# Scores and maxima of the next step ahead of this step's division, in three attentions

**Profiler page.** How to read it: one execution, slowest core, us unless ns; L and a number is a source line. 1 busy time by engine, 2 the same in 40 slices (tenths; PEclk the granted TensorE clock), 3 DMA queues, 4 the chain that set the end, 5 groups by cost and what they waited for, 6 DMA issues and landing times.

```text
span 1391.1 us, 15218 instructions
## 1 busy us (share of the span) xinstructions
PE 993.2 (71%) x6623; PEld 511.7 (37%) x6623; DVE 408.8 (29%) x966; ACT 239.8 (17%) x483; POOL 81.8 (6%) x74
## 2 busy tenths in 40 slices
PE   4998987666675665756656566656556789899987
PEld 3865842212121111111111111111111588799875
DVE  4756421011011100101011010110101467785584
ACT  3534210000000000000000000000000355543452
POOL 1300000000020000000000000000000053200020
PEclk9999899789787888788788877887877798999998
DMA  9996789999999999999999999999999451144311
GB/s 399 380 371 235 325 354 429 427 428 427 428 426 428 429 428 428 425 429 428 428 428 427 427 428 428 427 428 429 425 428 429 183 220 62 61 182 175 133 57 46
DMA packets 34771, 482.47 MB, mean 347 GB/s; under 512 B 3854, under 2 KB 3856, under 8 KB 5520
## 3 DMA queue, kind: packets, MB, share of 16 engines
q1 hardware_dynamic: 34240, 479.92, 82.4%
q10 hardware_dynamic: 288, 1.05, 0.2%
q0 software_dynamic: 176, 0.53, 0.1%
HBM read 480.43 MB, written 1.05 MB: 346 GB/s over the span
## 4 chain that ended last, share of the span: by engine, by line
DMA 57%; PE 32%; DVE 5%; ACT 3%; issue 1%; POOL 1%; SPq 0%; POOLq 0%; DVEq 0%; ACTq 0%
DMA ring<-in_t_w 53%; PE PS L502 7%; PE PS L490 6%; PE PS L1000 5%; PE PS L1046 3%; DMA ring<-in_t_e_a 2%; DMA ring<-in_t_mod 2%; ACT S L615 2%; PE PS L681 1%; PE PS L479 1%; PE PS L799 1%; PE PS L777 1%; PE PS L582 1%; POOL RR L460 1%; DVE S L596 1%
## 5 line engine op out<-in xcount | busy, mean ns | idle before, releaser
L1000 PE MATMUL PS<-ring,S 128*32 128x512 f32 x2016 | 317.0, 761 | 216.8 <-DMA ring<-in_t_w 214.3
L1046 PE MATMUL PS<-ring,S 128*32 128x512 f32 x1008 | 171.8, 816 | 103.3 <-DMA ring<-in_t_w 94.4
L1000 PEld LDWEIGHTS PS<-ring,S 128*32 128x32 f32 x2016 | 61.9, 125 | 449.6 <-DMA ring<-in_t_w 334.4
L508 DVE COPY S<-PS 128x512 f32<-128x512 f32 (+2 forms) x47 | 32.1, 683 | 310.3 <-PE PS L1046 291.3
L502 PE MATMUL PS<-SR,RR 128*128 128x256 f32 x736 | 117.4, 285 | 1.2 <-DVE ab L1432 0.9
L1046 PEld LDWEIGHTS PS<-ring,S 128*32 128x32 f32 x1008 | 33.7, 131 | 224.3 <-DMA ring<-in_t_w 147.5
L502 PEld LDWEIGHTS PS<-SR,RR 128*128 128x128 f32 x736 | 103.7, 189 | 2.5 <-DVE ab L1432 1.2
L454 ACT ACTIVATE RR<-ring 128x1024 fp32r<-128x1024 f32 (+3 forms) x95 | 89.5, 1005 | 38.4 <-DMA ring<-in_t_e_a 18.0
L1548 DVE TENSOR_SCALAR S<-PS,KC 128x256 f32<-128x256 f32 x16 | 7.7, 484 | 280.4 <-PE PS L1030 280.4
L510 ACT ACTIVATE S<-PS 128x512 f32<-128x512 f32 (+2 forms) x50 | 27.9, 568 | 343.1 <-PE PS L479 338.2
L460 DVE TENSOR_TENSOR RR<-ring,RR 128x1024 fp32r<-128x1024 f32 (+2 forms) x76 | 84.2, 1155 | 8.5 <-ACT RR L454 8.5
(11 more groups left out here) (311 smaller groups left out, 962.2 us busy)
## 6 DMA issues: line engine op xcount, KB each, us to landing
ring<-in_t_w SPq DMA_DIRECT2D x189, 2048.0 KB, 31.3
ring<-in_t_mod SPq DMA_DIRECT2D x12, 2048.0 KB, 13.0
ring<-in_t_out SPq DMA_DIRECT2D x6, 2048.0 KB, 8.0
S<-in_t_w SPq DMA_DIRECT2D x3, 2048.0 KB, 12.1
ring<-in_t_e_g SPq DMA_DIRECT2D x2, 2048.0 KB, 7.8
ring<-in_t_o_q SPq DMA_DIRECT2D x2, 2048.0 KB, 8.0
ring<-in_t_o_k SPq DMA_DIRECT2D x2, 2048.0 KB, 8.8
ring<-in_t_o_v SPq DMA_DIRECT2D x2, 2048.0 KB, 8.4
```

The lines of the kernel that those rows point to most:

```text
L508: lane.e.tensor_copy(dst, src).then_inc(*lane.mark(out_of(key), *names))
L1000: m = pe.e.matmul(PS[32 * j:32 * j + 32, b, :], expert_rows(2 * k + kk, e_, e_ + 1), place[name, e_, k][:, kk, 512 * j:512 * j + 512], sta ...
L1046: m = pe.e.matmul(PS[q:q + 32, b, :], HT[e_ % 2][:, 128 * s + 32 * j:128 * s + 32 * j + 32], place["w2", e_, j][:, s, 512 * dh:512 * dh + ...
```

**Starting point.**

| what | before |
|---|---|
| median of 3 runs | 1392.32 us (1392.32 to 1393.35) |
| the profiled execution's own time, its span | 1392.85 us, 1391.1 us |
| TensorE (PE) busy | 993.2 us, 71% |
| VectorE (DVE) busy | 408.8 us, 29% |
| ScalarE (ACT) busy | 239.8 us, 17% |
| chain that ended last | DMA 57%, PE 32%, DVE 5%, ACT 3% |
| idle times of PE in the first attention, 95 to 141 us | 1.45, 2.65, 0.64, 2.01, 0.17, 0.93 us |
| in the even attention, 1156 to 1205 us | 0.62, 1.95, 1.40, 1.64, 1.02, 1.97 us |
| in the odd attention, 1310 to 1361 us | 1.69, 2.66, 2.12, 1.22, 1.97 us |

**Computes.**

```python
# first block: 8 query heads, 2 key/value heads, 512 keys; then an expert-choice FFN (16 experts)
s = jnp.einsum('bqkgd,bskd->bkgqs', qb, k).astype(jnp.float32) * scale
p = jax.nn.softmax(s, axis=-1).astype(v.dtype)
return jnp.einsum('bkgqs,bskd->bqkgd', p, v)
...
# second block, even layer: 8 heads of causal latent attention (width 96) and
# 8 heads of sliding-window attention with ALiBi and a sink in the denominator
o_mla = causal_block_attention(qm, km, v_m)
o_swa = sliding_window_sink_attention(q_s, k_s, v_s, sinks, slopes)
return x + (o * jax.nn.silu(gate)) @ w_out
...
# second block, odd layer: 16 heads, causal, with cumulated forget gates in the logits
o = causal_block_attention(q, k, v, log_cum=log_cum)
return x + (o.reshape(B, S, FOX_WIDTH) * jax.nn.silu(gate)) @ w_out
```

**Modification.** In each of the three attentions, the parts of step n+1 that come first (scores on TensorE, maxima on VectorE, exponents on ScalarE) are listed one iteration earlier than before. A prologue does them for step 0; the iteration n then has, on TensorE: transposes of n-1, scores of n+1, a turn of side work, the values of n-1, a second turn. On VectorE: copy out n-1, maxima of n+1, turn, division of n, turn. On ScalarE: copy out n-1, exponents of n+1, turns. The number of instructions is the same. The even attention in full, the other two alike:

```diff
 # pe_program, even
-        for n in range(len(A2) + 1):
+        def scores_even(n):
             if n < len(A2):
                 ...
-            turn(side)
+
+        scores_even(0)
+        for n in range(len(A2) + 1):
             if n:
                 for r in range(2):
                     pe.wait_ge(("e", "p", n - 1, r))
                     transposes(pe, ("e", "t", n - 1, r), ALL6,
                                [A2_PB[(2 * (n - 1) + r) % 4][:, 128 * s:128 * s + 128] for s in range(4)])
+            scores_even(n + 1)
             turn(side)
             if n:
                 ...values_flipped(...)
+            turn(side)
         rest(side)
 # dve_program, even
-        for n in range(len(A2) + 1):
-            gate_finish(dve, "e", late)
+        def largest_even(n):
             if n < len(A2):
                 ...
+
+        largest_even(0)
+        for n in range(len(A2) + 1):
+            gate_finish(dve, "e", late)
+            if n:
+                turned_out(dve, "e", n - 1, 1, A2_PT, 2)
+            largest_even(n + 1)
             turn(side)
             ended = A2[n - 2] if n >= 2 and A2[n - 2]["last"] else None
             if ended:
                 gated(dve, None, "e", ended, OT, ("product",))
-            if n:
-                turned_out(dve, "e", n - 1, 1, A2_PT, 2)
             if n < len(A2):
                 for r in range(2):
                     divide(...)
 # act_program, even
-        for n in range(len(A2) + 1):
+        def exponents_even(n):
             if n < len(A2):
                 ...
+
+        exponents_even(0)
+        for n in range(len(A2) + 1):
             if n:
                 turned_out(act, "e", n - 1, 0, A2_PT, 2)
+            exponents_even(n + 1)
             if n >= 2 and A2[n - 2]["last"]:
                 gated(None, act, "e", A2[n - 2], OT, ("high",))
             turn(side)
             turn(side)
```

More of the change, by code:

```diff
@@ L886, in beside, with scores @@
                 yield
+        def scores(n):
+            i, hn = A1[n]
+            for g in range(2):
+                banks.take((1, "s", n, g), ALL6)
+            for g in range(2):
+                pe.wait_ge(banks.was[1, "s", n, g])
+            pe.wait_ge(out_of(("QT", 0)), out_of(("QT", 1)), out_of("KT"))
+            for g in range(2):
+                pe.e.matmul(PS[:, banks.of[1, "s", n, g], :], QT[64 * g:64 * g + 64, i, 128 * hn:128 * hn + 128],
+                            KT[64 * g:64 * g + 64, :], start=True, stop=True).then_inc(*pe.mark((1, "s", n, g)))
         side = beside()
+        scores(0)
         for n in range(9):
[L890 to L899, removed]
-            turn(side)
             if n:
@@ L905, in pe_program @@
                                [PB[(2 * (n - 1) + g) % 4][:, 128 * s:128 * s + 128] for s in range(4)])
+            if n + 1 < 8:
+                scores(n + 1)
             turn(side)
+            if n == 0:
+                turn(side)
             if n and n % 2 == 0:
@@ L1201, in pe_program, with scores_odd @@
         pe.wait_ge(*[out_of((nm, n2)) for nm in ("q0", "q1", "k0", "k1") for n2 in range(2)], out_of("flT"), "kq")
-        for n in range(len(A3) + 1):
+        def scores_odd(n):
             if n < len(A3):
@@ L1216, in pe_program @@
                         score_mark(pe, m, "o", n, r, hh == len(step["heads"][0]) - 1)
-            turn(side)
+        scores_odd(0)
+        for n in range(len(A3) + 1):
             if n:
@@ L1222, in pe_program @@
                                [A3_PB[(2 * (n - 1) + r) % 4][:, 128 * s:128 * s + 128] for s in range(4)])
+            scores_odd(n + 1)
             turn(side)
@@ L1442, in dve_program, with maxima @@
         side = beside()
-        for n in range(9):
+        def maxima(n):
+            i, hn = A1[n]
+            for g in range(2):
+                idx = 8 * i + 4 * g + hn
+                c = slice(idx, idx + 1)
+                dve.wait_ge((1, "s", n, g))
+                dve.settle(dve.e.tensor_reduce(mx1[:, c], PS[:, banks.of[1, "s", n, g], :], AX.X, ALU.max))
+                dve.e.tensor_scalar(nm1[:, c], mx1[:, c], -0.125, None, ALU.mult).then_inc(*dve.mark((1, "nm", n, g)))
+        maxima(0)
+        for n in range(9):
+            if n:
+                probabilities_out(dve, n - 1, 1)
+            if n + 1 < 8:
+                maxima(n + 1)
+            turn(side)
             if n < 8:
                 i, hn = A1[n]
[L1446 to L1452, removed]
-            if n:
-                probabilities_out(dve, n - 1, 1)
-            if n < 8:
                 for g in range(2):
@@ L1779, in dve_program, with largest_odd @@
         dve.wait_ge(out_of("cumulated"))
-        for n in range(len(A3) + 1):
-            gate_finish(dve, "o", late)
+        def largest_odd(n):
             if n < len(A3):
@@ L1787, in dve_program @@
                             lambda h: cmask[:, 256 - nk:256], 0.125, shift=fl[:, step["i"], hs[0]:hs[-1] + 1:2])
+        largest_odd(0)
+        for n in range(len(A3) + 1):
+            gate_finish(dve, "o", late)
+            if n:
+                turned_out(dve, "o", n - 1, 1, A3_PT, 2)
+            largest_odd(n + 1)
             turn(side)
@@ L1791, in dve_program @@
                 gated(dve, None, "o", ended, OT3, ("product",))
-            if n:
-                turned_out(dve, "o", n - 1, 1, A3_PT, 2)
             if n < len(A3):
@@ L1928, in act_program, with exponents_mix @@
         act.wait_ge(out_of(("QT", 0)), out_of(("QT", 1)), out_of("KT"), "kr")
-        for n in range(9):
+        def exponents_mix(n):
             if n < 8:
@@ L1938, in act_program @@
                         *act.mark((1, "e", n, g), out_of((1, "s", n, g))))
-            turn(side)
+        exponents_mix(0)
+        for n in range(9):
             if n:
                 probabilities_out(act, n - 1, 0)
+            exponents_mix(n + 1)
+            turn(side)
             turn(side)
@@ L2106, in act_program, with exponents_odd @@
             turn(side)
-        for n in range(len(A3) + 1):
+        def exponents_odd(n):
             if n < len(A3):
@@ L2110, in act_program @@
                     exponents(act, "o", A3[n], n, r, A3_PB[(2 * n + r) % 4], nm4, sm4, columns(A3[n], r, 16))
+        exponents_odd(0)
+        for n in range(len(A3) + 1):
             if n:
                 turned_out(act, "o", n - 1, 0, A3_PT, 2)
+            exponents_odd(n + 1)
             if n >= 2 and A3[n - 2]["last"]:
```

**Effect.** The kernel needs nearly the same time, 0.25% less.

| what | before | after |
|---|---|---|
| median of 22 runs each | 1392.01 us (1389.49 to 1395.04) | 1388.29 us (1381.14 to 1396.52) |
| ratio | | 0.9975, 95% interval 0.9964 to 0.9985 |
| the profiled execution's own time, its span | 1392.85, 1391.1 us | 1388.27, 1386.5 us |
| PE busy | 993.2 us | 995.2 us |
| even loop, first scores to end of last values product | 48.83 us | 50.51 us |

The kernel got faster by 0.25% (3.5 us by the ratio, 3.7 us by the medians), where 12 us were forecast; and in the profiled executions the loops of the two layers that should have brought 9.5 us of it take longer. The runs after also spread more widely (15 us instead of 6).

A forecast was written before the change was run, and what follows sets the result against it. TensorE was taken to be held in all three attentions by the values product's wait for ScalarE's copy. Savings of 4.5 + 5 + 2.5 = 12 us from 1392.3 gave 1380.3 us, 8 times in 10 between 1372 and 1389.

The forecast's parts named there:

- First attention, 3 us saved and 2.5 us of it handed on: First attention: of 7.9 us idle 3 us saved, VectorE becoming the limit; 2.5 counted, as unused DMA share absorbs earlier experts.
- The values products wait for ScalarE's copy: All three attentions: TensorE idles 1.40 to 2.66 us before the values product; ScalarE's next exponents, 2.08 us, precede its copy.
- Of 8.6 us idle I keep some 2.2 at the start and 2 at the end: Even attention: 2.2 us idle stays before the first transposes for less filler, 2 at the end; about 4.5 us saved.
- the odd layer likewise: Odd attention: 9.7 us idle, treated like the even one; 5 us saved.
- A step of the even layer takes TensorE 6.4 us: Even attention: scores 1.7, transposes 0.9, values 1.0, gates 2.9 us, where products were 8.36 us apart; VectorE's loop fits below.
- No work is added.: All three attentions: the change only turns the order round, copy first and exponents after, without adding work.
- The other side: Maxima wait for scores behind transposes, division behind maxima: some 18 steps each 0.3 us longer, 1397 us; slower chance 0.06.

**Why the prediction was wrong.**

The forecast was 1380.3 us, from savings of 4.5 us in the even layer, 5 us in the odd layer and 2.5 us that the first attention hands on. Measured were 1388.29 us, 3.7 us below before.

**Main cause.** The gain comes from the first attention (with its new order alone the kernel took 1389.78 us against 1391.87 us, ratio 0.9982, interval 0.9971 to 0.9994), while the two layers gain nothing (changed alone: ratio 1.0008, interval 0.9998 to 1.0018). They gain nothing because the waits moved instead of vanishing, and because the clock fell behind them. At the head of each loop VectorE does the maxima of two steps before its first division, and TensorE has two pieces of side work there, one fewer than before. TensorE then stands idle for 3.64 + 0.54 us in the even and 2.22 + 0.34 us in the odd layer. Further on it waits 1.75 and 2.74 us more ahead of transposes, in steps in which GpSimd splits weights. Behind the even head its granted clock falls to 0.50; in the odd loop it is 0.66 from 1314 to 1319 us, behind the head, and again from 1344 to 1349 us, behind a wait of 1.79 us.

Two experiments show the parts. With two more pieces of side work in step 0, and nothing else changed, the kernel took 1383.05 us, ratio 0.9941, and the two loops together 93.1 instead of 101.1 us. With GpSimd's splits held back until the last division, the later waits were gone and the loops took 92.6 us; this is one execution, and 3.9 of its 8.5 us are TensorE's time for the same matmuls, since the clock did not fall in its odd loop.

Step by step:

- *First attention, 3 us saved and 2.5 us of it handed on.* Right in size: -2.5 us when changed alone, with an interval of 0.8 to 4.0 us. TensorE's idle time there fell from 7.9 to 5.0 us, and VectorE took over as the limit, as said: the transposes now wait for its division (2.58 and 1.62 us). An earlier start arrives in full: from the experts' start to the landing of the even layer's weights it is 907.1 to 907.9 us in eight executions whose starts differ by 5.6 us. That the DMA engines' unused share is the reason was not tested.
- *The values products wait for ScalarE's copy, because the next exponents stand ahead of it; the change removes that wait.* The wait vanished as forecast. But its deeper cause was missed. The exponents were late because the maxima were, and the maxima were late because one instruction of 0.17 us was held for up to 2.3 us while GpSimd split weights. In the chain that ended last in the kernel before, this instruction stands with 2.29 us directly ahead of the 2.08 us of exponents that the prediction blamed. With these splits held back the kernel before lost nearly all those waits in the old order too (even layer: 1.40 and 1.64 us to nothing; odd layer: 2.66 and 2.12 us to 0 and 0.21 us), in the one execution taken. In the new order the same hold lies ahead of the division, and came back as 0.34 and 1.41 us (even) and 0.95 and 1.79 us (odd) ahead of the transposes. With the splits held back these four were gone.
- *"Of 8.6 us idle I keep some 2.2 at the start and 2 at the end"; the odd layer likewise.* This is the step that failed. The end was right, 1.96 us. The start was 4.18 us in the even layer, since the division of step 0 comes only behind the maxima of step 1: first transposes 8.7 us behind the first scores instead of 7.4. In the odd layer start and end together were as forecast, 4.5 us. But the middle kept 1.75 us (even) and 2.74 us (odd), which the sum had at zero. Idle time fell by 0.7 and 2.4 us, not by 4.5 and 5.
- *A step of the even layer takes TensorE 6.4 us, and VectorE's part of a step fits below it.* Near: the four terms given add up to 6.5, and at the full clock and without idle time two values products followed each other after 6.7 us. Around a held instruction it was 7.6 us.
- *"No work is added."* True of instructions, not of time: the same matmuls took 85.60 us of PE in the two loops instead of 80.56, at a granted clock of 0.93 instead of 0.97 and 0.96. These 5.0 us were in no term of the sum, and they alone outweigh the 3.1 us of idle time saved. With the two layers changed alone it was 84.86 us, 4.3 us more. Part of this is chance: behind the same waits at the head of the odd loop the clock fell in two executions and stayed in a third.
- *The other side, 0.3 us more per step since the division stands behind the maxima.* Its mechanism is part of what happened, but in step 0 and in the steps with a GpSimd split, not in every step. It is no argument for the reverse order: with the division ahead of the maxima in all steps the kernel took 1400.41 us, ratio 1.0056, since the exponents, and ScalarE's half of the gated output behind them, then came too late.

One caution about the profiled pair. Its spans differ by 4.6 us, but the pieces are 3.45 us up to the landing of the even layer's weights (first attention and router), 4.5 us in the entry to the even layer, and 3.4 us lost again from there to the end, 2.3 of them in the two loops. The 4.5 us are no work of the change: from the landing of those weights to the first transposes of the keys and queries the executions took 61.9 us (before), 57.4 (after), and 62.8, 62.7, 64.2, 62.7, 57.4 and 62.7 us in the six experiments, with the same code there; two of the long ones have the whole change in them. The granted clock between 1085 and 1105 us was 0.90 and 0.91 in the two short ones and 0.64 to 0.80 in the others. So such a piece has to be taken out before two traces are compared. How often it is short in the executions behind the medians is not shown.

**What to carry to other kernels.**

When a software pipeline is made one step deeper, cost the prologue by itself: what each engine must now finish before the first late part can start, and what the fastest engine has to do meanwhile. Filler spread evenly over the steps is in the wrong place after such a change; here two pieces moved to step 0 brought 4.7 us on top (ratio 0.9941 instead of 0.9975), more than the 3.5 us of the reordering itself. Whether they would have helped the old order as well was not tried. And before an order is changed to remove a wait, follow the wait back over instructions that take far more than their usual time: a hold by another engine moves with the order and does not go away.

**What the runs showed of the hardware that was not expected.**

- A VectorE instruction on 2 or 4 columns took 1.6 to 2.3 us instead of 0.17 us, eight times in two kernels, while GpSimd ran a two-input operation of 2.36 us on SBUF, and ended within 0.04 us of it; with GpSimd's work out of the way none did. It is not listed as a wait: the profile shows it as busy time.
- TensorE's clock fell to 1.2 GHz not only behind the pause of 3.64 us but also, in the kernel before, behind one of 1.95 us (even layer: granted 0.61 from 1168 to 1172 us), while a pause of 2.66 us in the odd layer left it at 1.00. With the layers unchanged and only the first attention reordered, it was the other way round: 1.00 behind the pause of 1.97 us (1169 to 1173 us), 0.66 behind the one of 2.65 us (1339 to 1344 us). And the same code with the same pauses kept the clock in one execution and lost it in another, which cost 3.3 us in the first attention. The wider spread of the runs after (15 us instead of 6) may come from this, but no run tests it.
